# Rolled against unrolled: the loop over eight experts in a one-core two-layer encoder

### What is the reference?

```python
def moe_swiglu(h, router, w13, w2):
    ...
    top_val, top_idx = lax.top_k(logits, TOP_K)      # TOP_K = 2
    gate = jax.nn.softmax(top_val, axis=-1)
    combine = jnp.einsum('tk,tke->te', gate, jax.nn.one_hot(top_idx, N_EXPERTS, dtype=jnp.float32))
    out = jnp.zeros_like(t)
    for e in range(N_EXPERTS):                       # 8 experts, 1024 -> 2 x 3584 -> 1024
        out = out + combine[:, e:e + 1].astype(t.dtype) * swiglu(t, w13[e], w2[e])
```

### What does the change do?

On SyncE, TensorE, ScalarE and VectorE the written-out loop over rounds of two experts becomes a loop of the chip. `Fori` runs its body with the index in a register of that engine: on TensorE, ScalarE and VectorE rounds 0, 1 and 2 (experts 0 to 5); on SyncE rounds 1 and 2, as round 0 stays apart there. Experts 6 and 7 stay written out. Inside the body, counts and addresses that contain `i` are computed from the register. The operations and their order stay.

```diff
@@ SyncE
-            for i in range(1, EXPERTS // 2 - 1):
+            with sp.Fori(1, EXPERTS // 2 - 1) as i:
                 for item in plan_e:
                     wait_free_e(sp, item[3], i)
                     expert_unit(item, i)
@@ TensorE
-            for i in range(EXPERTS // 2 - 1):
+            with pe.Fori(0, EXPERTS // 2 - 1) as i:
                 for e in range(2):
                     one_expert(i * 2 + e, e, i)
@@ ScalarE
-            for i in range(EXPERTS // 2 - 1):
+            with act.Fori(0, EXPERTS // 2 - 1) as i:
                 for e in range(2):
                     n = i * 2 + e
                     expert(n, n * 16 + 16)
@@ VectorE
-            for i in range(EXPERTS // 2 - 1):
+            with dve.Fori(0, EXPERTS // 2 - 1) as i:
                 for e in range(2):
                     n = i * 2 + e
                     expert(n, n * 16 + 16, None, 1 - e)
```

### What does the profiler show before the change?

How to read it: one execution, slowest core, us unless ns; L and a number is a source line. 1 busy time by engine, 2 the same in 40 slices (tenths; PEclk the granted TensorE clock), 3 DMA queues, 4 the chain that set the end, 5 groups by cost and what they waited for, 6 DMA issues and landing times.

```text
span 1940.0 us, 35245 instructions
## 1 busy us (share of the span) xinstructions
PE 1851.5 (95%) x15348; PEld 1123.1 (58%) x15348; DVE 761.2 (39%) x2119; ACT 286.0 (15%) x611; POOL 198.0 (10%) x318
## 2 busy tenths in 40 slices
PE   7998998999998999889879999999999999999997
PEld 3445445677763558788745555555555555555453
DVE  3114113100007255866335535344353534445333
ACT  2113113000000225434210000000000000000000
POOL 1110110100001233642200000000000000000000
PEclk9999999999998999999989999999999999999998
DMA  9442351635542101100267999999999999999992
GB/s 362 170 137 80 132 172 44 195 131 173 148 173 87 38 9 23 29 21 7 93 261 281 414 404 407 406 392 417 399 415 402 405 409 395 415 404 406 416 371 99
DMA packets 137631, 472.49 MB, mean 244 GB/s; under 512 B 30104, under 2 KB 59056, under 8 KB 94464
## 3 DMA queue, kind: packets, MB, share of 16 engines
q1 hardware_dynamic: 134592, 460.05, 61.6%
q0 software_dynamic: 2080, 7.37, 1.2%
q10 hardware_dynamic: 800, 2.76, 0.4%
HBM read 460.04 MB, written 10.10 MB: 242 GB/s over the span
## 4 chain that ended last, share of the span: by engine, by line
PE 87%; DVE 6%; ACT 2%; DMA 2%; issue 1%; SPq 0%; POOL 0%; DVEq 0%; POOLq 0%
PE ps L1275 19%; PE ps L679 13%; PE ps L801 13%; PE ps L1251 10%; PE ps L1283 10%; PE ps L739 8%; PE ps L1258 5%; PE ps L752 3%; PE ps L855 2%; PE ps L768 1%; DMA arena<-yd,arena 1%; PE ps L1199 1%; DVE arena L1883 1%; PE ps L687 1%; PE ps L1206 1%
## 5 line engine op out<-in xcount | busy, mean ns | idle before, releaser
L1275 PE MATMUL ps<-arena 128*64 128x256 f32 x3584 | 397.1, 379 | 0.7 <-DVE arena L2096 0.7
L679 PE MATMUL ps<-arena 128*128 128x128 f32 (+11 forms) x2114 | 334.2, 332 | 33.4 <-DVE arena L1870 9.1
L1275 PEld LDWEIGHTS ps<-arena 128*64 128x64 f32 x3584 | 255.9, 137 | 151.2 <-issue 29.0
L679 PEld LDWEIGHTS ps<-arena 128*128 128x128 f32 (+4 forms) x2114 | 248.2, 187 | 111.1 <-issue 56.5
L801 PE MATMUL ps<-arena 128*128 128x512 f32 x576 | 251.6, 592 | 2.0 <-DMA arena<-wqkv 2.0
L2146 DVE TENSOR_TENSOR arena<-arena,ps 64x256 f32<-64x256 f32 x168 | 71.3, 426 | 395.4 <-ACT arena L1583 395.2
L1283 PE MATMUL ps<-arena 128*32 128x256 f32 x3584 | 205.7, 381 | 0.5 <-issue 0.5
L1251 PE MATMUL ps<-arena 128*64 128x512 f32 x896 | 203.3, 598 | 0.0
L801 PEld LDWEIGHTS ps<-arena 128*128 128x128 f32 x576 | 107.4, 190 | 127.7 <-issue 125.3
L1583 ACT ACTIVATE arena<-ps 64x256 f32<-64x256 f32 x168 | 63.2, 376 | 751.2 <-PE ps L1275 550.3
L1283 PEld LDWEIGHTS ps<-arena 128*32 128x32 f32 x3584 | 111.6, 110 | 89.1 <-issue 22.4
(11 more groups left out here) (249 smaller groups left out, 1222.5 us busy)
## 6 DMA issues: line engine op xcount, KB each, us to landing
arena<-mw SPq DMA_DIRECT2D x336, 1024.0 KB, 11.8
arena<-wqkv SPq DMA_DIRECT2D x36, 1024.0 KB, 8.6
arena<-fw SPq DMA_DIRECT2D x32, 1024.0 KB, 6.7
arena<-wrkv SPq DMA_DIRECT2D x12, 1024.0 KB, 6.4
arena<-awo SPq DMA_DIRECT2D x4, 1024.0 KB, 6.2
arena<-bwo SPq DMA_DIRECT2D x4, 1024.0 KB, 9.9
xg<-arena POOLq DMA_DIRECT2D x8, 384.0 KB, 9.4
arena<-xg SPq DMA_DIRECT2D x7, 384.0 KB, 15.7
```

The source lines that it names most:

```text
L679: last = mm(o, a, b, start=(n == 0), stop=(n == len(pairs) - 1))
L1275: last = mm(ps[r, g % 4, 0:256], picked[:, b, k, 0:64], w[:, k, a * 256:(a + 1) * 256], start=(k == 0), stop=(k == KB - 1))
```

### How fast was the old version?

| what | us |
|---|---|
| time, median of 3 | 1946.71 |
| the profiled execution's own time | 1941.92 |
| its span, first to last instruction | 1940.0 |
| TensorE busy | 1851.5 (95% of the span) |
| VectorE busy | 761.2 (39%) |
| ScalarE busy | 286.0 (15%) |
| `L1275`, "up" product of 64 tokens | 397.1 |
| `L1283`, "up" product of the other 32 | 205.7 |
| `L1251`, "down" product of 64 tokens | 203.3 |
| `L1258`, "down" product of the other 32 | 108.9 |

### Faster or slower?

Slower: a run takes 0.76% more time than it did.

| kernel | median, us | lowest to highest | runs |
|---|---|---|---|
| before | 1945.5 | 1943.17 to 1948.93 | 6 |
| after | 1958.07 | 1955.15 to 1963.04 | 6 |

The ratio is 1.0076, with a 95% interval of 1.0063 to 1.0089: 14.8 us slower (12.3 to 17.3), of 1945.5. The two medians differ by 12.6 us.

What follows compares the result with a forecast made beforehand. The prediction took TensorE to bound the experts, with the DMA engines full as well. It summed 1946.7 us before, 8 for the jumps and 5 for the counts to about 1960 us, with a range of 1948 to 1982.

Steps and rivals of the forecast that it cites:

- TensorE bounds the experts: In the experts TensorE is busy for all 90.00 of 90 us, so whatever it loses is added to the end.
- The other engines' loops add nothing: Loops of VectorE, ScalarE and SyncE: nothing added, each having several us of room behind six ring slots and two groups.
- A jump back costs about 4 us (3 to 5), 8 us for two: TensorE's two jumps back: each 2.9 us as at VectorE's last loop, up to 5 us; together 6 to 10, about 8.
- The counts from registers add about 5 us: Sequencer work at 270 waits in six experts: 38 us if two steps each were exposed, mostly hidden, taken as 5 us.
- The way to a time that is not slower: At TensorE's jumps fetch runs ahead and its queue covers arithmetic: about 1947 us; chances faster 0.04, within 0.3% 0.21.

### Why it came out so

The kernel became 14.8 us slower (12.3 to 17.3) because TensorE, which multiplies through the experts without a gap, stands still for 5 us at each of its two jumps back and, 24 multiplications after the restart, waits for instructions once more. The trace after the change shows 8.0 us lost at the first jump and 8.4 us at the second.

**TensorE bounds the experts, so that its losses are added to the end: held.** The stretch from the first expert to the end of the seventh grew by 15.3 us, and the two jumps' 16.4 us are the only places in it where TensorE has a new gap. With the loop on TensorE alone the kernel lost 14.5 us by the medians (ratio 1.0073, 1.0047 to 1.0100).

**The other engines' loops add nothing: held.** With the loops of SyncE, ScalarE and VectorE alone the ratio was 1.0008 (0.9995 to 1.0020).

**A jump back costs about 4 us (3 to 5), 8 us for two: the term was half of what it had to be, as the two cost 16.4 us.** The prediction took the 2.8 us that follow the first jump in VectorE's last loop and added up to 2 us for full DMA engines. It called these engines half idle at VectorE's loop; there they are nearly idle, with a share of 0.03 (last column but one):

```profile
1929.44:1932.27 2.83, 0.00 (x0) 0.00 (x0) 0.00 (x0) 0.00 (x0) 0.00 (x0) 0.70 0.03 9
```

The gap itself lay at the upper end of the price and just above it, 4.93 and 5.16 us. With the weight transfers around the jumps all but taken away it was 2.79 and 2.48 us, so what lengthens it is the traffic of the DMA engines, by about 2.4 us. The price left out what comes behind the gap, some 3 us more at each jump:

- A second gap after just 24 multiplications, 1.10 and 0.38 us. It comes at the same instruction at all seven jumps that were traced, and not after a pause of 5.1 us without a jump. At all seven a second instruction packet of 16 KB starts 2.2 to 2.5 us before the gap ends. I take it for the next block of instructions; no run holds back this packet alone. With the DMA engines full it starts 3.1 to 3.4 us after the restart, with them nearly idle 0.4 to 1.3 us.
- The clock, which hardly adds to that. After 5 us without a multiplication TensorE was granted 1.2 in place of 2.4 GHz: 24 multiplications took 4.50 and 5.39 us, and 2.81 us after a gap of 2.8 us, where the clock stayed. But with the loop on TensorE alone 24 multiplications in 4.73 and in 4.11 us were followed by second gaps of 0.88 and 1.49 us, 5.6 us together both times, so the slow multiplications ran in time in which the second block was still to come. Whether that block would come sooner at full clock with full DMA engines is not shown. A pause of 5.1 us put in by a wait, with no jump, slowed the restart by 3.05 and 2.33 us: there, with no second block to wait for, the clock costs its full time.

That the gap is a fetch of instructions rests on three observations: TensorE waits for nothing that the profile shows; multiplication goes on 2.7 to 2.9 us after an instruction packet starts, at all seven jumps; and that packet starts 2.1 to 2.4 us into the gap where the DMA engines are full, and at the beginning of the gap or before it where they are nearly idle, which is the difference between the gaps. The Trainium skill, on the page "Runtime: NRT & Kernel Launch", section "Instruction fetch mechanics", says that a taken branch to a target outside the sequencer's current two pages "forces a DMA fetch of the target page before execution can continue". This trace agrees: a round takes 21 packets of 16 KB on TensorE's queue, so that the head of its body lies far back, and one such packet starts in the gap of 4.93 us.

**The counts from registers add about 5 us: failed; they cost nothing.** With TensorE's counts computed from a register in six experts and no jump, the ratio was 0.9994 (0.9977 to 1.0010). That trace shows no wait of TensorE in the experts.

The way to a time that is not slower needed both a fetch that runs ahead across the jump and hidden arithmetic: the second held, the first did not.

So the sum of 1960 us was close to the measured 1958.07 in part by luck, as errors met: by the trace the jumps were 8.4 us dearer than taken, the counts were 5 us cheaper, and the kernel before took 1945.5 us in six runs where the sum began at 1946.7. One execution's 16.4 us stand against 12.6 us between the medians; the rest is not explained.

### What carries over to other kernels?

Price a chip loop on the engine that bounds the kernel by its jumps back: with a long body and full DMA engines a jump here cost about 8 us of TensorE, 5 us as a gap and some 3 us at the restart, where instructions were waited for again. On the three engines with room the same loop was free here, so roll those and leave the bounding engine written out, or give its loop fewer jumps: one in place of two cost 7.9 us in place of 16.4. Computed counts in waits were free on TensorE here.

### What did the hardware show that was not expected?

- TensorE's clock fell to half for a restart after 4.9 to 5.2 us without a multiplication, and did not after 2.5 and 2.8 us.
- Instructions share the DMA engines with the data: the gap at the same jump was 2.5 to 2.8 us with these engines at 0.12 to 0.21 and 4.9 to 5.2 us with them full, as the instruction packet started some 2.4 us later.
- A jump met two such waits, the second 24 multiplications later. Where the slow multiplications between them were faster, the second wait was longer (4.73 and 0.88 us, 4.11 and 1.49).
- ScalarE loads its function table anew at the head of each further round, 1.28 us, at 1256.71 and at 1486.60 us, which the kernel before did not do there. It is hidden: with the loops of SyncE, ScalarE and VectorE alone both loads are there, and the ratio was 1.0008.
